# A decoder layer's first norm: x asked for ahead of slab 0, sums of squares in four column tiles, broadcasts as transposes

**Profiler page.** How to read it: one execution, slowest core, us unless ns; L and a number is a source line. 1 busy time by engine, 2 the same in 40 slices (tenths; PEclk the granted TensorE clock), 3 DMA queues, 4 the chain that set the end, 5 groups by cost and what they waited for, 6 DMA issues and landing times.

```text
span 588.2 us, 8825 instructions; the slowest of 8 cores (584.1 to 588.2 us)
## 1 busy us (share of the span) xinstructions
PE 562.5 (96%) x3287; PEld 454.3 (77%) x3287; DVE 309.1 (53%) x484; ACT 172.9 (29%) x235; POOL 48.7 (8%) x49
## 2 busy tenths in 40 slices
PE   2599999999999999999999999999999999999995
PEld 2488888888888888888888888997968887566663
DVE  3399857767677677653131121577578465331101
ACT  4423442232232232232211211534560344221100
POOL 2000000000000000000000000625861000000000
PEclk9999999999999999999999999999999999999999
DMA  7997286878978978954555353209576489999995
GB/s 194 348 334 271 65 291 181 265 244 277 266 242 280 287 239 267 304 160 155 198 214 208 139 211 143 72 23 309 201 242 228 138 247 293 337 339 341 333 339 197
DMA packets 24521, 138.54 MB, mean 236 GB/s; under 512 B 2848, under 2 KB 3104, under 8 KB 12192
## 3 DMA queue, kind: packets, MB, share of 16 engines
q1 hardware_dynamic: 24480, 137.99, 72.0%
HBM read 137.71 MB, written 0.26 MB: 235 GB/s over the span
## 4 chain that ended last, share of the span: by engine, by line
PE 86%; DMA 8%; SPq 3%; DVE 1%; issue 1%; ACT 1%; DVEq 0%; ACTq 0%
PE ps L1124 19%; PE ps L1122 19%; PE ps L1123 19%; PE ps L1302 10%; DMA ring<-stream 6%; PE ps L1178 2%; SPq L367 2%; PE ps L1179 2%; DMA h<-xT 2%; PE ps L1183 2%; PE ps L1262 2%; PE ps L1264 2%; PE ps L1263 2%; PE ps L1139 1%; PE ps L1402 1%
## 5 line engine op out<-in xcount | busy, mean ns | idle before, releaser
L804 DVE TENSOR_TENSOR w_lo<-raw,w_hi 128x2048 fp32r<-128x2048 f32 x29 | 66.5, 2293 | 115.4 <-ACT w_hi L555 115.4
L1122 PE MATMUL ps<-n_hi,w_hi 128*128 128x512 f32 x312 | 121.4, 389 | 0.0
L1123 PE MATMUL ps<-n_lo,w_hi 128*128 128x512 f32 x312 | 121.4, 389 | 0.0
L1124 PE MATMUL ps<-n_hi,w_lo 128*128 128x512 f32 x296 | 115.1, 389 | 0.0
L555 ACT ACTIVATE w_hi<-raw 128x2048 fp32r<-128x2048 f32 x29 | 55.4, 1911 | 80.6 <-PE ps L1124 80.4
L1122 PE MATMUL ps<-mid,w_hi 128*128 128x512 f32 (+1 forms) x208 | 74.3, 357 | 0.0
L1123 PE MATMUL ps<-mid,w_hi 128*128 128x512 f32 (+1 forms) x208 | 74.1, 356 | 0.0
L1124 PE MATMUL ps<-mid,w_lo 128*128 128x512 f32 (+1 forms) x208 | 74.1, 356 | 0.0
L764 DVE SCALAR_TENSOR_TENSOR ada_ring<-ada_ring,sc 128x1024 f32<-128x1024 f32 x56 | 66.4, 1220 | 4.0 <-DMA ada_ring<-ada_rest 3.6
L1123 PEld LDWEIGHTS ps<-n_lo,w_hi 128*128 128x128 f32 x312 | 58.6, 188 | 12.3
L1122 PEld LDWEIGHTS ps<-n_hi,w_hi 128*128 128x128 f32 x312 | 58.6, 188 | 12.1
(11 more groups left out here) (259 smaller groups left out, 754.2 us busy)
## 6 DMA issues: line engine op xcount, KB each, us to landing
ring<-stream SPq DMA_DIRECT2D x59, 1024.0 KB, 14.5
ada_ring<-ada_rest SPq DMA_DIRECT2D x56, 512.0 KB, 8.6
raw<-up SPq DMA_DIRECT2D x18, 1024.0 KB, 8.1
raw<-down SPq DMA_DIRECT2D x11, 1024.0 KB, 6.1
slab<-ada_head SPq DMA_DIRECT2D x8, 1024.0 KB, 22.0
first_raw<-first_up SPq DMA_DIRECT2D x8, 512.0 KB, 19.3
h<-xT SPq DMA_DIRECT2D x4, 512.0 KB, 11.8
ring<-xw SPq DMA_DIRECT2D x1, 800.0 KB, 5.3
```

The costliest lines, as they stand in the source:

```text
L804: v.tensor_tensor(w_lo[u % 2][:], raw[u % 2][:], w_hi[u % 2][:].bitcast(F32), ALU.subtract).then_inc(lo_done, 1)
L1122: pe.matmul(dst, whi, xhi, start=first, stop=False, skip_group_check=True)
L1123: pe.matmul(dst, whi, xlo, start=False, stop=False, skip_group_check=True)
L1124: return pe.matmul(dst, wlo, xhi, start=False, stop=last, skip_group_check=True)
```

**Timings so far.**

- time, median of 3: 587.82 us (587.61 to 588.1)
- profiled execution, span of its slowest core: 588.2 us
- spans of the eight cores: 584.1 to 588.2 us
- TensorE products busy: 562.5 us, 96%
- VectorE / ScalarE busy: 309.1 us, 53% / 172.9 us, 29%
- DMA moved: 138.54 MB, mean 236 GB/s
- median landing of an x piece / a slab / first weights: 11.8 / 22.0 / 19.3 us after its issue

**Reference program.**

```python
# D_MODEL 1024, SEQ 512, D_FF 2816, float32
def rmsnorm(x, g):
    return x * lax.rsqrt(jnp.mean(x * x, axis=-1, keepdims=True) + 1e-6) * g
def modulate(x, shift, scale):
    return x * (1.0 + scale[:, None, :]) + shift[:, None, :]

mod = silu(c) @ w_ada + b_ada                  # 9 vectors of 1024
sh1, sc1, gt1, ... = jnp.split(mod, 9, axis=-1)
n1 = modulate(rmsnorm(h, g_ffn1), sh1, sc1)    # the first norm
h = h + 0.5 * gt1 * swiglu(n1, w1_ffn1, w3_ffn1, w2_ffn1)
# then the two token mixers on 64 own tokens a core, and a second FFN
```

**Patch.** x is requested before slab 0, and slab 0 in two halves, the scale's first. The queue then waits for x's third piece before it asks for slab 1. Seven squares go to ScalarE and one to VectorE, each into a tile of its own, and nothing is added on VectorE. TensorE sums each square with `share` (1/1024) as the 32-column weight, for each block of 128 tokens into another quarter of the partitions of one bank. ScalarE copies that out, TensorE transposes it, ScalarE takes the root. The broadcasts are transposes of a repeated column. VectorE's order in a chunk changes too: scale's dot first, the scale without waiting for the shift's dot, `nx`, and then the shift, for which ScalarE's rounding of `nx` + shift now waits.

```diff
@@ -175,6 +175,8 @@
         neg_tri = sb("neg_tri", [P, P], at=ada_at)
         neg_ones = sb("neg_ones", [P, P], at=ada_at + 512)
         token_rstd = sb("token_rstd", [P, NB], at=ada_at + 1024)
+        sum_rows = sb("sum_rows", [P, P], at=ada_at + 1536)
+        squares = sb("squares", [P, KD, S], at=n_hi_at)
 
 
         spare_at = place[0]
@@ -247,7 +249,7 @@
         silu_c, c_wide = sem("silu_c"), sem("c_wide")
         head_sum, head_mod, head_scale = sem("head_sum"), sem("head_mod"), sem("head_scale")
 
-        sq0, sum0, col_sum0, rstd0 = sem("sq0"), sem("sum0"), sem("col_sum0"), sem("rstd0")
+        sq0, sq0_dve, col_sum0, rstd0 = sem("sq0"), sem("sq0_dve"), sem("col_sum0"), sem("rstd0")
         rstd_wide, nx0, n0_hi, n0_lo = sem("rstd_wide"), sem("nx0"), sem("n0_hi"), sem("n0_lo")
 
         raw_in = [sem(f"raw_in{i}") for i in range(2)]
@@ -374,10 +376,14 @@
                 sp_q.dma_start(raw[u % 2][:].rearrange("p (k n) -> p k n", n=256), up1[u - 4]).then_inc(raw_in[u % 2], 16)
 
             sp_q.dma_start(cols[:], columns).then_inc(small_in, 16)
-            sp_q.dma_start(slab[:, 0], ada_head[0]).then_inc(ring_in[0], 16)
             for i in range(4):
                 sp_q.dma_start(h[:, 2 * i:2 * i + 2, :], xT[:, 2 * i:2 * i + 2, :]).then_inc(x_in[i], 16)
+            sp_q.wait_ge(small_in, 16)
+            sp_q.dma_start(slab[:, 0, 1, :], ada_head[0][:, 1, :]).then_inc(small_in, 16)
+            sp_q.dma_start(slab[:, 0, 0, :], ada_head[0][:, 0, :]).then_inc(ring_in[0], 16)
             for k in range(KD):
+                if k == 1:
+                    sp_q.wait_ge(x_in[2], 16)
                 if k:
                     sp_q.dma_start(slab[:, k], ada_head[k]).then_inc(ring_in[k], 16)
                 if k >= FIRST_RING:
@@ -521,12 +527,9 @@
             for c in range(2):
                 act.wait_ge(c_wide, c + 1)
                 a.activation(sc[:, c * S:(c + 1) * S], ps[:, c, :], ACT.Copy).then_inc(silu_c, 1)
-            for m in range(KD):
+            for m in range(KD - 1):
                 act.wait_ge(x_in[m // 2], 16)
-                if m >= 3:
-                    act.wait_ge(sum0, m - 2)
-                dst = nt[:, m % 2, :] if m else ssq[:]
-                a.activation(dst, h[:, m, :], ACT.Square).then_inc(sq0, 1)
+                a.activation(squares[:, m, :], h[:, m, :], ACT.Square).then_inc(sq0, 1)
 
             def first_hi(k):
                 act.wait_ge(ring_in[KD + k], 16)
@@ -535,11 +538,15 @@
                 a.activation(chunk(w_hi, k), first_raw[k % FIRST_RING][:], ACT.Copy).then_inc(hi_done, 1)
 
             act.wait_ge(col_sum0, 1)
-            a.activation(token_rstd[:], ps[:, 4, 0:NB], ACT.Sqrt, bias=eps[:]).then_inc(rstd0, 1)
+            a.activation(sum_rows[:], ps[:, 4, 0:P], ACT.Copy).then_inc(rstd0, 1)
+            act.wait_ge(col_sum0, 2)
+            a.activation(token_rstd[:], ps[:, 5, 0:P].rearrange("p (b r) -> p b r", r=P // NB)[:, :, 0], ACT.Sqrt,
+                         bias=eps[:]).then_inc(rstd0, 1)
             a.preload_act_table(ACT.Silu)
             first_hi(0)
             for m in range(KD):
                 act.wait_ge(nx0, m + 1)
+                act.wait_ge(head_mod, m + 1)
                 a.activation(n_hi[:, m, :], nx[:, m, :], ACT.Identity, bias=mod[:, m:m + 1]).then_inc(n0_hi, 1)
                 if m == 0:
                     a.activation(ssq[:], ps[:, 7, :], ACT.Copy).then_inc(rstd_wide, 1)
@@ -772,13 +779,25 @@
 
             def first_dots(m):
 
-                dve.wait_ge(ring_in[m], 16)
-                for y in range(2):
-                    dot(slab[:, m, y, :], mod[:, y * KD + m:y * KD + m + 1], head_sum)
+                dve.wait_ge(*((ring_in[m], 16) if m else (small_in, 32)))
+                dot(slab[:, m, 1, :], mod[:, KD + m:KD + m + 1], head_sum)
+                if m == 0:
+                    dve.wait_ge(rstd0, 2)
+                    v.reciprocal(token_rstd[:], token_rstd[:]).then_inc(rstd0, 1)
+                    first_scale(0)
+                    dve.wait_ge(ring_in[0], 16)
+                dot(slab[:, m, 0, :], mod[:, m:m + 1], head_sum)
+                if m:
+                    first_scale(m)
+
+            def first_scale(m):
+                dve.wait_ge(head_sum, 2 * m + 1)
+                v.scalar_tensor_tensor(out=nscale[:, 0, m:m + 1], in0=nscale[:, 0, m:m + 1], scalar=mod[:, KD + m:KD + m + 1],
+                                       in1=cols[:, C_G + m:C_G + m + 1], op0=ALU.add, op1=ALU.mult).then_inc(head_scale, 1)
+
+            def first_shift(m):
                 dve.wait_ge(head_sum, 2 * m + 2)
                 v.tensor_tensor(mod[:, m:m + 1], mod[:, m:m + 1], cols[:, C_BADA + m:C_BADA + m + 1], ALU.add).then_inc(head_mod, 1)
-                v.scalar_tensor_tensor(out=nscale[:, 0, m:m + 1], in0=nscale[:, 0, m:m + 1], scalar=mod[:, KD + m:KD + m + 1],
-                                       in1=cols[:, C_G + m:C_G + m + 1], op0=ALU.add, op1=ALU.mult).then_inc(head_scale, 1)
 
             def first_nx(m):
 
@@ -807,21 +826,18 @@
             v.tensor_scalar(nscale[:, 0, :], cols[:, C_BADA + KD:C_BADA + 2 * KD], 1.0, None, ALU.add).then_inc(head_scale, 1)
             dve.wait_ge(head_scale, 1)
             dve.wait_ge(silu_c, 3)
+            dve.wait_ge(x_in[KD // 2 - 1], 16)
+            v.tensor_tensor(squares[:, KD - 1, :], h[:, KD - 1, :], h[:, KD - 1, :], ALU.mult).then_inc(sq0_dve, 1)
             first_dots(0)
-            for m in range(1, KD - 2):
-                dve.wait_ge(sq0, m + 1)
-                if m >= 2:
-                    dve.wait_ge(sum0, m - 1)
-                v.tensor_tensor(ssq[:], ssq[:], nt[:, m % 2, :], ALU.add).then_inc(sum0, 1)
-            dve.wait_ge(rstd0, 1)
-            v.reciprocal(token_rstd[:], token_rstd[:]).then_inc(rstd0, 1)
+            dve.wait_ge(col_sum0, 3)
+            first_nx(0)
+            first_shift(0)
             first_w_lo(0)
-            dve.wait_ge(col_sum0, 2)
-            first_nx(0)
             first_n_lo(0)
             for m in range(1, KD):
                 first_dots(m)
                 first_nx(m)
+                first_shift(m)
                 first_w_lo(m)
                 first_n_lo(m)
             lo1(4)
@@ -1127,22 +1143,23 @@
             pe.wait_ge(consts, 7)
             pe.wait_ge(silu_c, 1)
             for kk in range(KD):
-                ins = pe.matmul(ps[:, kk // 4, kk % 4 * P:(kk % 4 + 1) * P], cols[:, C_C + kk:C_C + kk + 1].to_broadcast([P, P]),
-                                ident[:], start=kk % 4 == 0, stop=kk % 4 == 3, skip_group_check=True)
+                ins = pe.transpose(ps[:, kk // 4, kk % 4 * P:(kk % 4 + 1) * P], cols[:, C_C + kk:C_C + kk + 1].to_broadcast([P, P]),
+                                   ident[:])
                 if kk % 4 == 3:
                     ins.then_inc(c_wide, 1)
 
 
-            for n, (tile, ready) in enumerate(((ssq[:], (sum0, KD - 3)), (nt[:, 0, :], (sq0, KD - 1)), (nt[:, 1, :], (sq0, KD)))):
-                pe.wait_ge(*ready)
+            for m in range(KD):
+                pe.wait_ge(*((sq0, m + 1) if m < KD - 1 else (sq0_dve, 1)))
                 for b in range(NB):
-                    ins = pe.matmul(ps[:, 4, b:b + 1], tile[:, b * P:(b + 1) * P], share[:, 0:1], start=n == 0 and b == 0,
-                                    stop=n == 2, skip_group_check=True)
+                    ins = pe.matmul(ps[b * 32:(b + 1) * 32, 4, 0:P], share[:, 0:32], squares[:, m, b * P:(b + 1) * P],
+                                    start=m == 0, stop=m == KD - 1, skip_group_check=True)
             ins.then_inc(col_sum0, 1)
-            pe.wait_ge(rstd0, 2)
+            pe.wait_ge(rstd0, 1)
+            pe.transpose(ps[:, 5, 0:P], sum_rows[:], ident[:]).then_inc(col_sum0, 1)
+            pe.wait_ge(rstd0, 3)
             for b in range(NB):
-                ins = pe.matmul(ps[:, 7, b * P:(b + 1) * P], token_rstd[:, b:b + 1].to_broadcast([P, P]), ident[:],
-                                start=b == 0, stop=b == NB - 1, skip_group_check=True)
+                ins = pe.transpose(ps[:, 7, b * P:(b + 1) * P], token_rstd[:, b:b + 1].to_broadcast([P, P]), ident[:])
             ins.then_inc(col_sum0, 1)
 
 
```

**Outcome.** Run time went down by 1.2%.

| | before | changed |
|---|---|---|
| time, median | 587.96 us (4 runs) | 581.3 us (4 runs, 580.95 to 581.54) |
| ratio to before | 1 | 0.9882 (95%: 0.987 to 0.9894) |
| profiled span, slowest core | 588.2 us | 579.9 us |
| spans of the eight cores | 584.1 to 588.2 us | 575.9 to 579.9 us |
| first large product, mean of cores / latest | 28.60 / 29.67 us | 20.74 / 22.28 us |

The kernel is 6.7 us faster. In some executions cores of one die were granted a lower clock and the kernel took 20 us or more longer; the times of this document leave those out. The last two lines are read from each core's timeline; the last is where the source line of the helper with three products first runs, which is the head's eighth chunk.

The account below looks back on a forecast made before the run. TensorE bounds the kernel, except its first 29 us, a serial chain. Earlier x, root near 16.5 and 4.5 us onward put the first product near 21.2, 8.0 earlier: 587.8 - 8.0 = 579.8 us, 8 in 10 between 577.3 and 584.3.

Parts of the forecast that it names:

- a gain there stays to the end: After the head: later transfers and splits follow TensorE's freed buffers, so the 8.0 us should leave the end nearly whole.
- x lands 3 us earlier: Head's first term: x, requested ahead of slab 0, is in at 12 to 13.5 us, some 3 us gained.
- The sums are cheap because the quarters overlap: Head's second term: squares summed as they come, most of four quarters' overlap expected, root near 16.5 us instead of 23.53.
- The counter-case: Head's sums: quarters don't overlap, 15 us in series, first product near 28.5; with chunk costs about 589.5 us; slower 0.03.
- Root to first product in 4.5 us: Head's third term: from root to first large product 4.5 us instead of 5.7, as the weight split follows ScalarE's sums.
- The counter-case's second half: Chunks after the first product: delayed slabs and the shift before each rounding cost over 1 us in two or three chunks.

**Why the prediction was right, and which terms of it missed.**

**What bounds it.** The prediction said that TensorE does nothing large before 29 us because of the serial chain of x, squares, sums, root, broadcast and weight split, and that a gain there stays to the end. That was right. The first large product came 7.9 us earlier in the mean over the cores (28.6 to 20.7) and 6.9 us earlier on the slowest core (29.2 to 22.3), and the time fell by 6.7 us (587.96 to 581.3). In all kernels but one, in which slab 1 and all behind it were asked for only when the first weights had landed, the last chunk of the head began 40.1 to 40.5 us after the first product, in the mean. So the main cause of the gain is the earlier first product. With the new order of requests alone the kernel took 4.2 us less than before; with the new sums, broadcasts and VectorE order alone it took 5.7 us less.

The traces split the way to the first product into three stretches (one execution each, means of the eight cores, us):

| kernel | x's last piece landed | from there to the root | root to first product |
|---|---|---|---|
| before | 16.7 | 6.2 | 5.7 |
| new order of requests alone | 12.8 | 6.3 | 5.7 |
| new sums, broadcasts and VectorE order alone | 15.8 | 3.0 | 4.1 |
| changed | 12.8 | 3.0 | 4.9 |
| changed, all sums in one quarter of the partitions | 12.9 | 5.6 | 4.1 |

**x lands 3 us earlier.** The prediction had the last of x in at 12 to 13.5 us, and counted 3 us for it. The landing was right, 11.6 to 13.6 us; the size was too small, since x's last piece landed 3.9 us earlier in the mean. The prediction had taken the 15.74 us at which the kernel before waited for x as x's end. That wait was for the third of four pieces; the last one landed at 17.0 us on that core.

**The sums are cheap because the quarters overlap.** The prediction put the root near 16.5 us; it was at 14.6 to 16.6, and at 16.64 on the slowest core. The overlap is there, and it is the larger part. From x's landing to the root the kernel before took 6.2 us, the changed kernel 3.0; with all sums written to one quarter of the partitions, so that nothing overlaps, it was 5.6. So 2.6 of the 3.2 us are overlap, and dropping VectorE's additions and summing while x lands brought some 0.6. As the root is not the last thing that the first product waits for, the loss of the overlap showed less at the end: the first product came 1.9 us later in the mean, and the kernel took 0.9898 of the time before in place of 0.9882, two ratios whose intervals overlap.

The prediction took the overlap from own-token products that lasted 379 ns each while 64 of them fitted into 10.7 us. That was not enough: whole-width products of this kernel last 0.39 us and start 0.23 us apart without any such parts. The conclusion held all the same, as those own-token products start in pairs, 0.007 us apart, with 0.21 us to the next pair. The counter-case, 15 us for 64 pieces in series, came out at 8.5 to 9.8 us, since TensorE's pace doubled on the way.

**Root to first product in 4.5 us.** This is the term that missed on the core that sets the time: 16.64 to 22.28 is 5.6 us, as much as before (5.7). The prediction had the first weights land "near 17"; on that core they landed at 19.7, ScalarE waited 1.55 us for them, and they alone were the chain. In the mean of the cores they landed at 18.1 us, as in the kernel before, which has the same bytes ahead of them and whose trace already showed 17.5 to 18.6 us. When all that is asked for behind them was held back, they landed at 17.5 us in the mean and were split by 18.2 us on every core; so the requests behind them explain 0.7 us in the mean, and the rest of the distance to 17 stays open.

The reason given for a shorter way, that the weight split now follows ScalarE's work and not TensorE's sums, was wrong too. In the kernel before the split already started 1.6 us after the root, directly behind ScalarE's load of its table, and it does so in each changed kernel in which the weights are there. What became shorter is the way from the split to the first product, 4.1 to 2.5 us on every core. Before, VectorE formed the low part of the weights first (at 26.26 us), and then `nx`, which ScalarE had to round before TensorE could start:

```profile
27.40 0.74 DVE L788 SCALAR_TENSOR_TENSOR nx<-h,nscale,ps 128x512 f32<-128x512 f32 x1
28.24 0.72 ACT L543 ACTIVATE n_hi<-nx,mod 128x512 fp32r<-128x512 f32 x1 [2.08 <-DVE nx L788]
```

Now `nx` stands ahead of the low part, here in the changed kernel, whose low part comes at 20.91 us:

```profile
18.59 0.75 DVE L807 SCALAR_TENSOR_TENSOR nx<-h,nscale,ps 128x512 f32<-128x512 f32 x1
```

These 1.6 us are as large as half of what the sums bring. No run changed VectorE's order alone; that it is the cause is read from the traces. With both broadcasts put back as products, the way from the split was 2.7 us, so the transposes are 0.2 us of it where the first weights are waited for.

**The rest of the gap.** The prediction forecast 8.0 us, and 6.7 were measured. On the slowest core the first product came at 22.3 us in place of 21.2 (its own terms, 16.5 and 4.5, add up to 21.0), and these 1.1 us are the root-to-product term. That leaves 6.9 us, which is the measured gain within its interval of 6.2 to 7.6 us. That the mean came out at 7.9, close to 8.0, is partly luck: x's landing brought 3.9 us and not 3, and the sums and the way behind the root brought less than forecast.

From one core to another, one thing more moves the head's end. TensorE's first large products come 0.43 us apart and later 0.23 us apart, and the slow stretch lasted from 3.0 to 6.1 us, in every kernel. Where it was 3.0 to 3.1 us, the last chunk of the head began 39.5 to 39.7 us after the first product, and where it was 6.0 to 6.1 us, some 41 us after it (the kernel that held slab 1 back left out). On the slowest core it was 3.9 us before and 5.6 us in the changed kernel. That costs it 0.8 us at this point. The cores as a whole do not share it: their means are 4.4 and 4.9 us, worth 0.2 us.

**The counter-case's second half**, that the later slabs and the shift ahead of each rounding would cost over 1 us per chunk, did not come: 40.5 against 40.2 us for seven chunks. The run that held slab 1 back shows that it is near: there TensorE waited ahead of its second or third chunk on five of the eight cores, and 1.7 us were lost in the mean.

**What to carry to other kernels.**

Where a kernel starts with a chain that the main engine waits for, take the chain apart on the slowest core and price each cut alone: two shares of 4.2 and 5.7 us gave 6.7 together, in part because a third thing, the first weights, became the wait. Once the chain is short, look up in the trace of the kernel before when everything that the first product needs lands: these weights landed at 18.1 us before and after. Holding back what is asked for behind them brought 0.7 us and moved the wait to the second chunk. The order of the engine that prepares the first product counts too: forming `nx` ahead of the weights' low part goes with 1.6 us.

Sums over partitions paid here when given to TensorE as their inputs arrived and in four column tiles. In one column tile, the same sums brought the root only 0.5 us forward of the old sums (19.1 to 18.5 us).

**What the runs showed of the hardware that wasn't expected.**

TensorE's pace changed by nearly two while the clock column stayed at 1.00. On the slowest core of the changed kernel, around 27.5 us:

```profile
27.11 0.63 PE L1196 MATMUL ps<-n_hi,w_lo 128*128 128x512 f32 x1
...
27.54 0.53 PE L1195 MATMUL ps<-n_hi,w_hi 128*128 128x512 f32 x1
...
27.91 0.39 PE L1196 MATMUL ps<-n_hi,w_lo 128*128 128x512 f32 x1
...
28.14 0.39 PE L1195 MATMUL ps<-n_hi,w_hi 128*128 128x512 f32 x1
```

Products start 0.43 us apart up to 27.54 and 0.23 us apart from 27.91, about as far as 1.2 and 2.4 GHz are from each other. Ahead of the first of them TensorE had been idle for 3.9 us. In the kernel before, products were slow too, after 3.0 us of idle time, from 29.2 to 32.8 us.

The column's 1.00 is not a measurement there. With all sums in one quarter, on core 1, TensorE ran 64 pieces without a gap, was then idle for most of 5 us, and went on with the first large products (stretch, TensorE's busy us and pieces, clock, DMA share, GB/s):

```profile
22.00:24.60 2.60, 0.16 (x1) 0.50 1.02 318
24.60:28.30 3.70, 3.49 (x8) 0.50 0.98 349
28.70:33.00 4.30, 4.30 (x20) 1.00 1.01 333
```

Here the column reads 0.50 where the products come 0.43 us apart, and 1.00 where they come 0.23 us apart. In the same trace it reads 1.00 from 9.6 to 14.6 us, where the pieces came at the slow pace, ahead of the first rise. So, as far as these rows go, the column tells the clock behind a first change of pace, and ahead of it the distance of the starts does. For the same reason a core's mean clock does not tell a slow core in these traces: core 2 of the kernel before has 0.980 and a span of 584.6 us, core 3 has 1.000 and 588.2 us.

The page "TensorE: Matmul & The Clock Gate" of the Trainium skill, section "What's actually happening", has the gated clock as the default, and activity as what opens it; with the sums in one quarter, where 64 pieces ran without a gap and a piece sank from 421 to 273 ns, the trace agrees.

Four products of 32 columns of weights, each into another quarter of the partitions, ran side by side: four pieces were done after 0.44 us and 16 after 1.08 us, where in one quarter a piece started every 0.21 us at the same slow pace, which makes 3.4 us for 16.

A transpose of a repeated column is one piece, the product with the identity is two: eight broadcasts of c took 1.94 us in place of 3.75.
